# Joining key search, attention and merge into one block, with other start rounds for the last three pairs and another queue for B

### Which function is being tuned?

```python
h = rms(x) * g1;  proj = h @ w_in            # u, q, k, v, qi, ki, wi, two gates
y_ssm = s5(u, A, B, C, D, dt)                # state space branch: tables from A, B, C, then a scan
# attention branch: an indexer scores all keys, each query keeps its best 256
iscore = sum_h wi[h] * relu(qi[h] @ ki.T)    # masked to keys at or before the query
idx    = top_k(iscore, 256)
y_att  = softmax(q @ k[idx].T / 8) @ v[idx]
merged = sigmoid(g_ssm) * (y_ssm @ w_proj_ssm) + sigmoid(g_att) * (y_att @ w_proj_attn)
x = x + merged @ w_out
x = x + ffn(rms(x) * g2)                     # silu(gate) * up, then down
```

### What was edited?

Three things are changed. (1) In the first block, the four loads of B move from ScalarE's queue to GpSimd's, behind two other loads, and the table steps begin with the second tile in place of the fourth. (2) The pairs' start rounds become 0, 11, 22, 33, 44, 49, 55 in place of 0, 11, ..., 66, so up to four pairs are in flight (four sets of small buffers); the last pair ends with round 87 in place of 98. (3) The merge becomes part of the search and attention block, without a barrier between; it runs through the columns from the last to the first, first half of the output channels first, and its vector work is placed around the last tile's reciprocal and normalisation. The load of the second gate weight's other half waits for the last selection instead of the barrier.

```diff
@@ first block, ScalarE
-            for g2 in range(2):
-                for BN, Bd in ((BNr, B_re), (BNi, B_im)):
-                    e.dma_start(out=BN[64 * g2:64 * g2 + 64, :, :], in_=...).then_inc(b_in.sem, 16)
             stats(0)
-                if tt == 2:
+                if tt == 0:
                     e.wait_ge(par_ok.sem, par_ok.at("ev"))
                     e.activation(out=DTt, in_=LDT, func=AF.Exp)...
-                if tt == 6:
+                if tt == 4:
                     e.wait_ge(ch.sem, ch.at("ph"))
-                if tt == 14:
+                if tt == 8:
                     e.wait_ge(ch.sem, ch.at("rot"))
@@ first block, VectorE
-                for _ in range(0 if tt < 3 else 4 if tt < 7 else 1):
+                for _ in range(0 if tt < 1 else 4 if tt < 5 else 1):
                     next(steps, None)
@@ first block, GpSimd, after w_in and C and before the iota
+            for g2 in range(2):
+                for BN, Bd in ((BNr, B_re), (BNi, B_im)):
+                    e.dma_start(out=BN[64 * g2:64 * g2 + 64, :, :], in_=...).then_inc(b_in.sem, 16)
@@ search
         NF = 3
+        NB = 4
-        STAG = 11
+        START = (0, 11, 22, 33, 44, 49, 55)
-        for w in range(NP + NF - 1):
...
+        tasks = [(START[k - 1], START[k], idx_pieces(k)) for k in range(1, NP)]
+        tasks.append((0, 11, attn_pieces([0, 1])))
+        ATTN = (33, 44, 55, 66, 77, 82, 87)
+        for k in range(NP - 1):
+            tasks.append((ATTN[k], ATTN[k + 1], attn_pieces(sorted(pair[k]))))
+        for r in range(START[NP - 1] + 32):
+            live = [k for k in range(NP) if 0 <= r - START[k] < 32]
+            if r == START[NF] + 34:
                 order.append(("load",))
...
-        put_late(slots + 99)
+        tail = [item[1] for item in sorted(late, key=...)]
@@ merge, in the same block
+        groups = [(tc, oc) for half in range(2) for tc in (3, 2, 1, 0) for oc in range(4 * half, 4 * half + 4)]
@@ TensorE, behind the last attention product
+            for n, (tc, oc) in enumerate(groups):
+                if n == 0:
+                    e.wait_ge(pre_in.sem, 64)
+                    e.wait_ge(ix_re.sem, ix_re.at(len(ix_seq) - 1))
+                    e.wait_ge(ex.sem, ex.at(len(s_seq) - 1))
+                elif n == 1:
+                    e.wait_ge(o_cp.sem, o_cp.at(o_tiles[-1]))
+                else:
+                    e.wait_ge(m_pr.sem, m_pr.at(n - 2))
...
+                if n < 16 and oc == 0:
+                    e.wait_ge(ya_ok.sem, ya_ok.at(4 * tc + 3))
...
+                if n == 16:
+                    e.wait_ge(wg2_in.sem, 16)
@@ GpSimd, behind the search
+            e.wait_ge(u_ok.sem, u_ok.at(pair[NP - 1][1]))
+            e.dma_start(out=Wg2[1], in_=w_in_v[:, :, 3012:3524]).then_inc(wg2_in.sem, 16)
+            e.wait_ge(ya_ok.sem, ya_ok.at(o_tiles[-1]))
+            e.wait_ge(m_mm.sem, m_mm.at((0, 0)))
...
+            load_block(e, 0)
@@ VectorE, behind the search
+            for what, qt in tail[:-2]:
+                (invert if what == "or" else normalise)(qt)
+            for n, (tc, oc) in enumerate(groups):
+                if n == 1:
+                    invert(o_tiles[-1])
+                elif n == 2:
+                    normalise(o_tiles[-1])
...
-    def phase_merge():
...
```

More of the change, by code:

```diff
@@ L287, in act @@
             e.dma_start(out=DPR, in_=D_skip.rearrange("(g p) -> g p", p=16)).then_inc(lam_in.sem, 16)
-            for g2 in range(2):
-                for BN, Bd in ((BNr, B_re), (BNi, B_im)):
-                    e.dma_start(out=BN[64 * g2:64 * g2 + 64, :, :], in_=bass.AP(Bd.tensor, g2 * 1024, [[16, 64], [2048, 16], [1, 16]])).then_inc(b_in.sem, 16)
             stats(0)
@@ L462, in pool @@
                     e.dma_start(out=CN2[ri][:, :, 64 * g2:64 * g2 + 64], in_=bass.AP(Cd.tensor, g2 * 1024, [[64, 16], [2048, 16], [1, 64]])).then_inc(c_in.sem, 16)
+            for g2 in range(2):
+                for BN, Bd in ((BNr, B_re), (BNi, B_im)):
+                    e.dma_start(out=BN[64 * g2:64 * g2 + 64, :, :], in_=bass.AP(Bd.tensor, g2 * 1024, [[16, 64], [2048, 16], [1, 16]])).then_inc(b_in.sem, 16)
             e.iota(IOKI, pattern=[[1, 128]], base=0, channel_multiplier=0).then_inc(io_done.sem, io_done.up("iotak"))
@@ L927, in per_flight @@
         def per_flight(dt):
-            t = S.take([128, NF, 2], dt)
-            return [t[:, i, :] for i in range(NF)]
+            t = S.take([128, NB, 2], dt)
+            return [t[:, i, :] for i in range(NB)]
         cnt, sgn, gtd = [per_flight(F32) for _ in range(3)]
         cand, candx, drop, Ti, di = [per_flight(I32) for _ in range(5)]
-        UPI = [S.take([128, 2, 31], I32) for _ in range(NF)]
-        DNF = [S.take([128, 2, 31], F32) for _ in range(NF)]
+        UPI = [S.take([128, 2, 31], I32) for _ in range(NB)]
+        DNF = [S.take([128, 2, 31], F32) for _ in range(NB)]
         nn = per_flight(F32)
@@ L967, in phase_attn @@
         ya_ok = sig("at_ya")
+        MS = Region(arena, PRE_.cur, SCR1)
+        gate = [MS.take([128, 512], F32) for _ in range(4)]
+        mm = [MS.take([128, 512], F32) for _ in range(4)]
+        wg2_in = sig("m_wg2_in")
+        m_mm = sig("m_mm")
+        m_sg = sig("m_sg")
+        m_pr = sig("m_pr")
+        m_out = sig("m_out")
+        groups = [(tc, oc) for half in range(2) for tc in (3, 2, 1, 0) for oc in range(4 * half, 4 * half + 4)]
         def chunks(qt):
@@ L1014, in put_late @@
                     late.remove(item)
-        for w in range(NP + NF - 1):
[L1016 to L1025, removed]
-                order.append(("load",))
[L1027 to L1035, removed]
+        tasks = [(START[k - 1], START[k], idx_pieces(k)) for k in range(1, NP)]
@@ new lines, in phase_attn @@
+        tasks.append((0, 11, attn_pieces([0, 1])))
+        ATTN = (33, 44, 55, 66, 77, 82, 87)
+        for k in range(NP - 1):
+            assert ATTN[k] >= START[k] + 33
+            tasks.append((ATTN[k], ATTN[k + 1], attn_pieces(sorted(pair[k]))))
+        done = [0] * len(tasks)
+        for r in range(START[NP - 1] + 32):
+            live = [k for k in range(NP) if 0 <= r - START[k] < 32]
+            if r == START[NF] + 34:
+                order.append(("load",))
+            for t, k in enumerate(live):
+                i = r - START[k]
+                order.append(("bit", k, 31 - i))
+                if i == 31:
+                    order += [("post", k, 0), ("post", k, 1), ("sg", k, 0), ("sg", k, 1)]
+                    late += [(slots + 2, ("pick", k, 0)), (slots + 3, ("pick", k, 1))]
@@ L1036, in phase_attn @@
                 slots += 1
                 put_late(slots)
[L1038 to L1041, removed]
+                for m, (r0, r1, todo) in enumerate(tasks):
+                    if r0 <= r < r1:
+                        want = len(todo) * ((r - r0) * len(live) + t + 1) // ((r1 - r0) * len(live))
+                        for p in todo[done[m]:want]:
+                            put(p)
+                        done[m] = want
@@ L1042, in phase_attn @@
+        assert all(n == len(todo) for n, (_, _, todo) in zip(done, tasks))
+        put_late(slots + 4)
         for p in attn_pieces(sorted(pair[NP - 1])):
@@ L1045, in phase_attn @@
             put_late(slots)
-        put_late(slots + 99)
+        tail = [item[1] for item in sorted(late, key=lambda it: (o_done.index(it[1][1]), it[0]))]
         ix_seq = {}
@@ L1098, in pe @@
                     e.matmul(ps[7], lhsT=vv[:, kt, 0:128], rhs=PT[n % 2][:, 512:1024], start=(kt == 0), stop=(kt == qt)).then_inc(pv.sem, pv.up(n))
+            for n, (tc, oc) in enumerate(groups):
+                o, c = tsl(oc), csl(tc)
+                b = 4 * (n % 2)
+                if n == 0:
[6 more added lines that the diff above has]
+                    e.wait_ge(m_pr.sem, m_pr.at(n - 2))
+                for k in range(4):
+                    e.matmul(ps[b], lhsT=Wps[:, k, o], rhs=ysT[:, k, c], start=(k == 0), stop=(k == 3))
+                for k in range(8):
+                    i = e.matmul(ps[b + 1], lhsT=Wg1[:, k, o], rhs=xnT[:, k, c], start=(k == 0), stop=(k == 7))
+                i.then_inc(m_mm.sem, m_mm.up((n, 0)))
+                if n < 16 and oc == 0:
+                    e.wait_ge(ya_ok.sem, ya_ok.at(4 * tc + 3))
+                for k in range(4):
+                    e.matmul(ps[b + 2], lhsT=Wpa[:, k, o], rhs=yaT[:, k, c], start=(k == 0), stop=(k == 3))
+                if n == 16:
+                    e.wait_ge(wg2_in.sem, 16)
+                for k in range(8):
+                    i = e.matmul(ps[b + 3], lhsT=Wg2[oc // 4][:, k, tsl(oc % 4)], rhs=xnT[:, k, c], start=(k == 0), stop=(k == 7))
+                i.then_inc(m_mm.sem, m_mm.up((n, 1)))
         def act(e):
@@ L1112, in act @@
                     _, k, j = st
-                    b = k % NF
+                    b = k % NB
                     qt = pair[k][1]
@@ L1116, in act @@
                         e.wait_ge(isc_ok.sem, isc_ok.at(qt))
```

(62 more changed lines are left out.)

### Where does the old version spend its time?

The page is one execution under the profiler, slowest core; times in us unless marked ns, Lnnn a source line. Parts: engine busy times, 40 slices in busy tenths (PEclk is TensorE's granted clock), DMA queues, the critical chain, the costliest instruction groups (busy, mean ns, idle before and its releaser), DMA issues. The chain is left out here.

```text
span 1797.5 us, 20327 instructions; the slowest of 8 cores (1788.8 to 1797.5 us)
## 1 busy us (share of the span) xinstructions
PE 1162.6 (65%) x5515; PEld 471.4 (26%) x5515; DVE 950.4 (53%) x1434; ACT 801.5 (45%) x1214; POOL 358.0 (20%) x1056
## 2 busy tenths in 40 slices
PE   2523558722100065465564549999879999999999
PEld 1212224300000011111110104444434444444444
DVE  2887827677998886868655533433531111111111
ACT  3632125557787597888785642221541110011100
POOL 0001020023454443535464300000001000000000
PEclk9766558855555587677776679999999999999999
DMA  7250430000000000000005308001995947334022
GB/s 162 70 94 14 75 78 1 1 0 7 6 1 0 1 1 7 7 7 7 7 13 84 53 25 118 1 1 40 260 235 81 134 74 150 105 47 71 1 71 94
DMA packets 90489, 98.97 MB, mean 55 GB/s; under 512 B 31796, under 2 KB 69720, under 8 KB 90360
## 3 DMA queue, kind: packets, MB, share of 16 engines
q0 software_dynamic: 42384, 41.69, 16.4%
q1 hardware_dynamic: 43680, 55.69, 10.8%
q10 hardware_dynamic: 4312, 0.28, 0.2%
HBM read 116.85 MB, written 21.10 MB: 77 GB/s over the span
## 5 line engine op out<-in xcount | busy, mean ns | idle before, releaser
L1241 DVE TENSOR_SCALAR_CACHE_REDUCE arena<-arena 128x1664 uint8<-128x1664 f32 (+6 forms) x224 | 316.0, 1411 | 109.5 <-POOL arena L1196 81.7
L1125 ACT ACTIVATE arena<-arena 128x1792 int8<-128x1792 f32 (+6 forms) x224 | 304.5, 1360 | 93.9 <-POOL arena L1196 86.7
L1193 POOL TENSOR_SCALAR arena<-arena 128x1 int32<-128x1 f32 x434 | 176.6, 413 | 262.0 <-DVE arena L1241 129.7
L1067 PE MATMUL psall<-arena 64*128 64x512 bf16 (+3 forms) x76 | 39.8, 524 | 268.6 <-ACT arena L1110 267.6
L1569 ACT ACTIVATE arena<-psall 128x512 f32<-128x512 f32 x88 | 52.6, 598 | 325.2 <-PE psall L1550 325.2
L1579 DVE TENSOR_TENSOR arena<-arena,psall 128x512 bf16<-128x512 f32 x88 | 60.5, 688 | 248.4 <-ACT arena L1569 248.4
L1548 PE MATMUL psall<-arena 128*128 128x512 bf16 x704 | 168.0, 382 | 0.0
L1550 PE MATMUL psall<-arena 128*128 128x512 bf16 x704 | 166.3, 379 | 0.0
L1097 PE MATMUL psall<-arena 128*128 128x512 bf16 x136 | 63.9, 470 | 150.6 <-ACT arena L1132 130.3
L1561 PE MATMUL psall<-arena 128*128 128x512 bf16 x704 | 152.3, 379 | 3.7 <-DVE arena L1579 3.7
L1132 ACT ACTIVATE arena<-psall 128x1024 bf16<-128x1024 f32 x136 | 138.4, 1023 | 14.6 <-PE psall L1089 14.2
(11 more groups left out here) (254 smaller groups left out, 1835.4 us busy)
## 6 DMA issues: line engine op xcount, KB each, us to landing
arena<-x SPq DMA_DIRECT2D x32, 512.0 KB, 11.2
arena<-w_ffn_gate POOLq DMA_DIRECT2D x10, 1024.0 KB, 10.9
arena<-w_ffn_up POOLq DMA_DIRECT2D x10, 1024.0 KB, 16.4
x_scratch<-arena SPq DMA_DIRECT2D x16, 512.0 KB, 15.4
arena<-x_scratch SPq DMA_DIRECT2D x32, 256.0 KB, 3.5
y<-arena SPq DMA_DIRECT2D x32, 256.0 KB, 2.4
arena<-w_ffn_down POOLq DMA_DIRECT2D x2, 2816.0 KB, 28.9
arena<-w_in POOLq DMA_DIRECT2D x4, 1024.0 KB, 16.5
```

The source lines that it names most:

```text
L1125: e.activation(out=junk_a[ca.n % 2][:, 0:width(qt)], in_=isc[qt], func=AF.Sign, bias=bias, accum_out=cnt[b][:, 1:2]).then_inc(ca.sem, ca.u ...
L1193: e.tensor_scalar(out=drop[b][:, g:g + 1], in0=cnt[b][:, g:g + 1], scalar1=off[g], scalar2=DNF[b][:, g, j:j + 1], op0=ALU.is_lt, op1=ALU.m ...
L1241: e.tensor_scalar(out=junk_d[:, 0:width(qt)], in0=isc[qt], scalar1=thr, scalar2=None, op0=ALU.is_ge, op1=ALU.add, accum_out=cnt[b][:, 0:1] ...
```

### What were the times without the change?

| what | value |
|---|---|
| median of 3 runs | 1800.42 us (1798.3 to 1800.59) |
| profiled execution | 1799.13 us |
| its span on the slowest core | 1797.5 us (cores 1788.8 to 1797.5) |
| TensorE, VectorE, ScalarE, GpSimd busy | 1162.6, 950.4, 801.5, 358.0 us |
| counts of the search, VectorE (L1241) | 316.0 us in 224 |
| counts of the search, ScalarE (L1125) | 304.5 us in 224 |
| GpSimd candidate step (L1193) | 176.6 us in 434 |
| exp of attention, ScalarE (L1132) | 138.4 us in 136 |

### Did it help?

Change in run time: -1.4%.

The changed kernel takes 1774.43 us (median), the kernel before 1799.36 us beside it: a ratio of 0.9863 (95% interval 0.9846 to 0.988), 24.9 us less. The profiled execution's slowest core has a span of 1772.1 us.

The account below looks back on a forecast made before the run. The prediction took VectorE to bound the first block and gains ahead of barriers or serial chains to add: 18, 12 and 11 us make 41, and 1800 less 41 gives 1759 us, between 1738 and 1784.

Parts of the forecast that it names:

- three terms of 18, 12 and 11 us: Predicted savings in the first block, the search and the merge, in that order, taken to add up to 41 us.
- the term for the search: End of the search: ten rounds remain of 21, giving 20 us back, less perhaps 8 for moved counts; net 12 us off.
- Ten rounds in place of 21 at the end: Search rounds with two pairs or one in flight, 82 us before; attention alone needs some 60 us, so 20 us come back.
- the counts moved into the full rounds: Search: 17 counts of the narrow pairs move into rounds where ScalarE is busy 40.24 of 45 us, stretching those by perhaps 8.
- The first block, forecast 18 us off: First block: B on GpSimd's queue puts VectorE's first tile near 13 us, and earlier table steps fill idle time; 18 us off.
- the later gap: First block: VectorE's 9.11 us idle for statistics, mostly to be filled by table steps that start with the second tile.
- The merge, forecast 11 us off: Merge start: TensorE's 14.06 us idle goes, since starting with the last columns need not wait for the last tile; 11 us off.
- The feared cost of the gate weights' load beside the small transfers: Merge: the gate weights' load now runs beside small reciprocal transfers and may cost some of the gain; no separate size.
- The strongest way to end slower: First block and search: GpSimd's queue delays constants and the fourth pair overstretches rounds; about 1808 us, chance of slower 0.05.

### Why the prediction came out as it did

The forecast was 1759 us from three terms of 18, 12 and 11 us; measured were 1774 us, inside its range, 25 us under the kernel before where 41 were forecast. The direction and two of the three mechanisms were right; the term for the search was wrong.

**The main cause of the outcome.** The first block ends 10.3 us earlier and TensorE's pause between attention and merge shrinks from 13.4 to 0.2 us; the repacked search adds nothing (714.5 us from search start to last attention product before, 715.2 after). Undoing the first block alone costs 13 us (1787.6 us), making the merge wait for the last normalised tile alone costs 16 us (1790.8 us). With the slot counter alone mended, the search's gain appears and the kernel takes 1758.4 us.

**The search, forecast 12 us off.** Ten rounds in place of 21 at the end, "with the same attention in them", were to give 20 us back, and the counts moved into the full rounds to cost 8. Two steps failed. The first is that attention would stay the same. The change also altered the counter by which reciprocals and normalisations are put into VectorE's order: it now ticks once per pair in flight instead of three times a round. With two pairs or one left, a reciprocal came 24.9 us behind the copy that it belongs to; with the counter mended the same tile's came 6.1 us behind. ScalarE then waited 12.8 us for free result buffers, VectorE 23.3 us for reciprocals from memory (4.4 and 9.3 us with the counter mended), and attention ran 40.1 us on behind the last count instead of 22.7. The line that does this, `slots += 1` under a loop over the pairs in flight, belongs to the change, and the forecast had no term for it.

The second is the price of the moved counts. Between two runs that differ in the start rounds alone, both with the counter mended, the end gives back 20.4 us, as forecast, but the fifth pair's search ends 12.9 us later and not 8. Even with a sound counter the new start rounds are worth 6.9 us of the stage and not 12. The last count comes 17.1 us earlier in the change, but that is not all their work: the earlier issue of the merge's weights moves it by 8.3 us (from 691.5 to 683.2 us after search start), the start rounds by 9.7 (to 673.5).

Worked out from the stage times of the runs, in the order in which they were undone, its 0.7 us of loss are made of: earlier issue of the merge's weights -7.7 us (711.9 to 704.2), new start rounds -6.9 us (704.2 to 697.3), slow counter +17.9 us (697.3 to 715.2), and -2.6 us (714.5 to 711.9) between the kernel before and the run with its rounds, counter and load put back, which no run took apart. The forecast had nothing for the earlier load, which falls out of the same lines of the diff.

That the time fell into the range is in part luck: a gain that nobody forecast, 8 us of the earlier load, offset part of a loss that nobody forecast. By addition, an estimate that no run tested, the kernel would have taken about 1782 us without it, close to the upper bound of 1784. That the run with the counter mended comes to 1758.4 us, next to the 1759 of the forecast, does not bear out its terms either: there the first block gives 10 us, the search stage 17, of which the start rounds are 7, and the pause 13.

**The first block, forecast 18 us off, measured 10.3 at its end and 13 by undoing it.** The start was right: VectorE's first tile was put near 13 us and came at 11.99 us, where it had come at 24.30. Wrong was that steps from the second tile on would "fill most of the later gap". The gap moved: steps are still handed out one per tile from the sixth tile on, and while ScalarE waited for the projection of u, VectorE stood 8.47 us with table steps left to do, where the largest gap before had been 9.11 us. These steps then run alone at the end of the block, as before.

**The merge, forecast 11 us off, measured 15.0** (13.2 us of pause and 1.8 us in the merge itself, whose first matmuls no longer run at the lower clock that stood behind the pause). The mechanism was right, and starting with the last columns is what does it: with the wait for the last tile put back, in the same block and with no barrier, a pause of 13.14 us returned. The feared cost of the gate weights' load beside the small transfers was not isolated: one reciprocal transfer in that load's time kept VectorE 9.2 us, where the three others near the end of the stage cost it 3.7 to 5.4, inside attention and not at the merge.

The strongest way to end slower had one half in it: the fourth pair does stretch the full rounds, by 12.9 us. But the constants were not late (VectorE's table steps began at 22.57 us on the slowest core, before at 38.32 us), and with the counter mended the end gives back more than the rounds take (20.4 us).

The Trainium skill, page "PSUM — Partial Sum Buffer", section "Engine vs sequencer instructions", says that the queues of ScalarE, VectorE and GpSimd are strict FIFO. The trace agrees: a selection stood behind a normalisation that waited 5.04 us for memory, and TensorE waited 6.80 us for that selection.

### What carries over to other kernels?

When a static order places late steps by a counter of slots, ask what one tick is worth in time before and after a change: here a counter that slowed with the number of pairs in flight took 18 us of one stage (16 us of the kernel's time), more than a better packing and an earlier load had won there (7 and 8 us). Look at the serial chain behind the last unit of work, not only at when that unit ends. A bulk load is best issued where no small round trip that the order waits on falls into it: ten rounds made 8 us.

### What did the runs show of the hardware that was not expected?

Four loads of B as 64-byte pieces went through ScalarE's own queue, ahead of all its arithmetic. The first two held its instruction stream for 1.17 and 1.60 us, the third for 11.60 us and the fourth for 3.38 us; on all 8 cores it is the third that takes 10.8 to 12.2 us. Why the third was not shown. Through GpSimd's queue the same four took 0.87 or 0.88 us each, and ScalarE's first work on x started at 5.69 us. Four bulk loads by GpSimd, 5 MB as they land, brought the core's transfers to as much as 232 GB/s (in the run with the load at round 77), and in that traffic one round trip of reciprocals kept VectorE waiting for 9.2 us, where others near the end of the changed kernel's search stage cost 3.7 to 5.4 us.

A pause of 13 us on TensorE left the granted clock at 0.50 (1.2 GHz) in the first 4 us of work behind it; without the pause the same matmuls ran at 1.00 (2.4 GHz). In these kernels that is worth about 2 us beside the pause itself.
